# Two claim tables, and another way of reading the look-ups, in a product-key retrieval kernel

## The edit

- Two tables side by side, one for the claims of units 0 and 1, one for those of units 2 and 3. A look-up reads both (256 columns to a matmul, two picks to a PSUM bank, 8 groups to a unit in place of 4).
- `decide`: if the pick is alone in its own half's table, it takes the sum of the other half's; if not, its own half's rest alone counts.
- Units 2 and 3: mask and row sum are one VectorE step for each pick and table (`pick_out`), with no one-hot matrix of the second key half and nothing on ScalarE.
- Order: the look-ups of units 2 and 3 both lie in V unit 1, ahead of the posts of unit 2; `decide(3)` follows `lay_out(2)`.

```diff
@@ -85,6 +85,8 @@
 
 PICKS = UNITS * TOPK * P
 CLAIM = 2 * PICKS
+HALVES = 2
+LOOKS = TOPK // 2
 ABSENT = 1 << 20
 N_EXP = NKEY * NKEY
 
@@ -228,7 +230,7 @@
         hid_g = fixed("hid_g", [P, UNITS, TOPK])
         claims_at = at[0]
         claims = fixed("claims", [P, TOPK, NKEY])
-        table = fixed("table", [P, NKEY])
+        table = fixed("table", [P, HALVES, NKEY])
         gates = fixed("gates", [P, UNITS * TOPK])
         half_id = fixed("half_id", [P, UNITS, 2, TOPK])
         expert_v = fixed("expert_v", [P, UNITS, TOPK], U32)
@@ -237,7 +239,8 @@
 
 
         at[0] = uT_at
-        found = fixed("found", [P, 2, TOPK])
+        found = fixed("found", [P, HALVES, TOPK])
+        alone = fixed("alone", [P, TOPK])
         other = fixed("other", [P, TOPK])
         other_i = fixed("other_i", [P, 5, TOPK], U32)
         token = fixed("token", [P, TOPK])
@@ -665,8 +668,9 @@
                 pe.wait_ge(first_ready, unit + 1)
                 pe.wait_ge(claims_ready, unit + 1)
                 for k in range(TOPK):
-                    m = pe.matmul(sc[:, 0, 0:NKEY], hot_a[:, k, :], claims[:, k, :], start=unit == 0 and k == 0,
-                                  stop=unit == UNITS - 1 and k == TOPK - 1)
+                    c = NKEY * (unit // 2)
+                    m = pe.matmul(sc[:, 0, c:c + NKEY], hot_a[:, k, :], claims[:, k, :], start=unit % 2 == 0 and k == 0,
+                                  stop=unit % 2 == 1 and k == TOPK - 1)
                 m.then_inc(claimed, 1)
 
             def turn_first(unit):
@@ -682,19 +686,20 @@
                         m = pe.transpose(tr[:, group % 2, P * q:P * q + P], hot_a[:, 4 * group + q, :], ident)
                     m.then_inc(first_turned, 1)
 
-            def look_up(unit, lo=0, hi=4):
+            def look_up(unit, lo, hi):
 
                 pe.wait_ge(table_ready, 1)
                 for group in range(lo, hi):
-                    n = 4 * unit + group
+                    n = LOOKS * unit + group
                     if n < 2:
                         pe.wait_ge(ln_set, 8)
                     else:
                         pe.wait_ge(look_read, n - 1)
-                    pe.wait_ge(first_t_ready, n + 1)
-                    for q in range(4):
-                        m = pe.matmul(z[:, group % 2, P * q:P * q + P], hot_at[:, 4 * group + q, :], table[:, :],
-                                      start=True, stop=True)
+                    pe.wait_ge(first_t_ready, 4 * unit + group // 2 + 1)
+                    for q in range(2):
+                        c = HALVES * NKEY * q
+                        m = pe.matmul(z[:, group % 2, c:c + HALVES * NKEY], hot_at[:, 2 * group + q, :],
+                                      table[:, :, :].rearrange("p h b -> p (h b)"), start=True, stop=True)
                     m.then_inc(looked, 1)
 
             def post(unit):
@@ -724,18 +729,20 @@
             for unit in range(UNITS - 2, UNITS):
                 claim_experts(unit)
             turn_first(0)
-            look_up(0)
+            look_up(0, 0, LOOKS)
             post(0)
             for b in range(2):
                 pe.matmul(sc[:, b, :], alpha_i[:, :], x1[:, b, :], start=True, stop=False)
             beside = {
-                (0, 2): lambda: turn_first(1), (0, 3): lambda: look_up(1, 0, 2), (0, 6): lambda: look_up(1, 2, 3),
-                (0, 7): lambda: look_up(1, 3, 4), (0, 13): lambda: post(1),
-                (1, 2): lambda: turn_first(2), (1, 3): lambda: look_up(2, 0, 2), (1, 4): lambda: look_up(2, 2, 3),
-                (1, 5): lambda: look_up(2, 3, 4), (1, 10): lambda: post(2),
-                (1, 14): lambda: turn_first(3), (1, 15): lambda: look_up(3, 0, 2), (2, 0): lambda: look_up(3, 2, 3),
-                (2, 1): lambda: look_up(3, 3, 4), (2, 6): lambda: post(3),
+                (0, 0): lambda: turn_first(1), (0, 2): lambda: look_up(1, 0, 2), (0, 13): lambda: post(1),
+                (1, 0): lambda: turn_first(2), (1, 6): lambda: turn_first(3),
+                (1, 13): lambda: post(2), (2, 3): lambda: post(3),
             }
+            for group in range(2, LOOKS):
+                beside[0, 2 + group] = lambda group=group: look_up(1, group, group + 1)
+            for pair in range(LOOKS // 2):
+                beside[1, 1 + pair] = lambda pair=pair: look_up(2, 2 * pair, 2 * pair + 2)
+                beside[1, 7 + pair] = lambda pair=pair: look_up(3, 2 * pair, 2 * pair + 2)
             for unit in range(UNITS):
                 for k in range(TOPK):
                     if (unit, k) in beside:
@@ -887,24 +894,26 @@
                 for group in range(4):
                     act.wait_ge(first_turned, 4 * unit + group + 1)
                     if unit:
-                        act.wait_ge(looked, 4 * unit - 3 + group)
+                        act.wait_ge(looked, LOOKS * (unit - 1) + 2 * group + 2)
                     act.activation(hot_at[:, 4 * group:4 * group + 4, :].rearrange("p k s -> p (k s)"), tr[:, group % 2, :],
                                    ACT.Copy).then_inc(first_t_ready, 1)
 
             def sum_up(unit):
 
-                for group in range(4):
-                    act.wait_ge(look_cut, 4 * unit + group + 1)
-                    for q in range(4):
-                        k, c = 4 * group + q, P * q
-                        m = act.activation(z[:, group % 2, c:c + P], z[:, group % 2, c:c + P], ACT.Copy,
-                                           accum_out=found[:, unit % 2, k:k + 1])
+                for group in range(LOOKS):
+                    act.wait_ge(look_cut, LOOKS * unit + group + 1)
+                    for q in range(2):
+                        for half in range(HALVES):
+                            k, c = 2 * group + q, NKEY * (HALVES * q + half)
+                            m = act.activation(z[:, group % 2, c:c + NKEY], z[:, group % 2, c:c + NKEY], ACT.Copy,
+                                               accum_out=found[:, half, k:k + 1])
                     m.then_inc(look_read, 1)
 
             def table_out():
 
                 act.wait_ge(claimed, UNITS)
-                act.activation(table[:, :], sc[:, 0, 0:NKEY], ACT.Copy).then_inc(table_ready, 1)
+                act.activation(table[:, :, :].rearrange("p h b -> p (h b)"), sc[:, 0, 0:HALVES * NKEY], ACT.Copy)\
+                    .then_inc(table_ready, 1)
 
             unit_queries_out(0)
             for c in range(4):
@@ -931,7 +940,6 @@
             unit_gelu(3)
             for unit in range(2, UNITS):
                 first_out(unit)
-                sum_up(unit)
             act.activation(root_warm[:, :], con[:, 0:1], ACT.Sqrt)
             norm_root(2)
 
@@ -1230,21 +1238,42 @@
 
                 if unit == 0:
                     dve.wait_ge(claimed, UNITS)
+                elif unit < UNITS - 1:
+                    dve.wait_ge(posted, unit)
                 else:
-                    dve.wait_ge(posted, unit)
+                    dve.wait_ge(first_turned, 4 * unit)
                 one_hot(hot_a, unit, 0).then_inc(again_ready, 1)
-                link(one_hot(hot_b, unit, 1))
+                if unit < 2:
+                    link(one_hot(hot_b, unit, 1))
 
             def cut(unit, group):
 
-                dve.wait_ge(looked, 4 * unit + group + 1)
-                bank = z[:, group % 2, :].rearrange("p (q b) -> p q b", q=4)
-                dve.tensor_tensor(bank, bank, hot_b[:, 4 * group:4 * group + 4, :], ALU.mult).then_inc(look_cut, 1)
+                dve.wait_ge(looked, LOOKS * unit + group + 1)
+                bank = z[:, group % 2, :].rearrange("p (q h b) -> p q h b", q=2, h=HALVES)
+                dve.tensor_tensor(bank, bank, hot_b[:, 2 * group:2 * group + 2, :].unsqueeze(2)
+                                  .to_broadcast([P, 2, HALVES, NKEY]), ALU.mult).then_inc(look_cut, 1)
+
+            def pick_out(unit):
+
+                for group in range(LOOKS):
+                    dve.wait_ge(looked, LOOKS * unit + group + 1)
+                    for q in range(2):
+                        for half in range(HALVES):
+                            k, c = 2 * group + q, NKEY * (HALVES * q + half)
+                            bank = z[:, group % 2, c:c + NKEY]
+                            m = dve.scalar_tensor_tensor(out=bank, in0=con[:, K_COUNT:K_COUNT + NKEY],
+                                                         scalar=half_id[:, unit, 1, k:k + 1], in1=bank, op0=ALU.is_equal,
+                                                         op1=ALU.mult, accum_out=found[:, half, k:k + 1])
+                    m.then_inc(look_read, 1)
 
             def decide(unit):
 
-                dve.wait_ge(look_read, 4 * unit + 4)
-                link(dve.tensor_tensor(other[:, :], found[:, unit % 2, :], names(unit), ALU.subtract))
+                dve.wait_ge(look_read, LOOKS * (unit + 1))
+                mine, theirs = found[:, unit // 2, :], found[:, 1 - unit // 2, :]
```

(45 more changed lines are left out.)

## What the kernel has to compute

```python
N_KEYS, N_EXPERTS, PEER_HEADS, TOPK = 128, 128 * 128, 8, 16
def _peer_chunk(xc, w_peer_q, sub_keys_1, sub_keys_2, expert_u, expert_v):
    C = xc.shape[0]
    q = (xc @ w_peer_q).reshape(C, PEER_HEADS, 2, HALF_KEY)
    s1 = jnp.einsum('chd,nd->chn', q[:, :, 0], sub_keys_1)
    s2 = jnp.einsum('chd,nd->chn', q[:, :, 1], sub_keys_2)
    v1, i1 = lax.top_k(s1, TOPK)
    v2, i2 = lax.top_k(s2, TOPK)
    cand = (v1[..., :, None] + v2[..., None, :]).reshape(C, PEER_HEADS, TOPK * TOPK)
    cidx = (i1[..., :, None] * N_KEYS + i2[..., None, :]).reshape(C, PEER_HEADS, TOPK * TOPK)
    best, pos = lax.top_k(cand, TOPK)
    eidx = jnp.take_along_axis(cidx, pos, axis=-1).reshape(C, PEER_HEADS * TOPK)
    g = jax.nn.softmax(best, axis=-1).reshape(C, PEER_HEADS * TOPK)
    h = jnp.einsum('cd,ced->ce', xc, expert_u[eidx])
    a = jax.nn.gelu(h, approximate=False) * g
    return jnp.einsum('ce,ced->cd', a, expert_v[eidx])
```

## The kernel as it stood

| | before |
|---|---|
| three runs, us | 732.93, 732.97, 730.62 |
| the profiled execution, us | 732.25, its slowest core's span 730.5 |
| spans of the cores | 727.2 to 730.5 us, mean granted clock 0.861 to 0.873 |
| busy, slowest core | TensorE 488.4 us (67%), VectorE 362.0 (50%), GpSimd 212.7 (29%), ScalarE 84.7 (12%) |
| bytes moved by the core | 240.59 MB, mean 329 GB/s |
| chain that ended last | DMA 51%, VectorE 23%, TensorE 21% |

### One profiled run, no edit

The page is one execution under the profiler, slowest core; times in us unless marked ns, Lnnn a source line. Parts: engine busy times, 40 slices in busy tenths (PEclk is TensorE's granted clock), DMA queues, the critical chain, the costliest instruction groups (busy, mean ns, idle before and its releaser), DMA issues.

```text
span 730.5 us, 6368 instructions; the slowest of 8 cores (727.2 to 730.5 us)
## 1 busy us (share of the span) xinstructions
PE 488.4 (67%) x2508; PEld 204.3 (28%) x2508; DVE 362.0 (50%) x618; ACT 84.7 (12%) x267; POOL 212.7 (29%) x135
## 2 busy tenths in 40 slices
PE   3899999998665766597813035044375789997664
PEld 0122323343111212255603034040231434442111
DVE  0500497321100100239889999999975765570002
ACT  0000012543000010011010002100120012310000
POOL 0000000000000000004583547766887464554100
PEclk9899999999999999988966555556697699999998
DMA  8999999999999999999999999999999999999992
GB/s 241 340 342 348 333 341 327 345 341 340 342 336 339 344 339 339 335 336 344 336 341 337 340 340 334 335 343 337 328 343 337 336 330 336 336 340 336 337 331 91
DMA packets 35220, 240.59 MB, mean 329 GB/s; under 512 B 5288, under 2 KB 5544, under 8 KB 6092
## 3 DMA queue, kind: packets, MB, share of 16 engines
q0 software_dynamic: 18432, 124.09, 50.1%
q1 hardware_dynamic: 16758, 116.09, 47.1%
HBM read 249.78 MB, written 0.52 MB: 343 GB/s over the span
## 4 chain that ended last, share of the span: by engine, by line
DMA 51%; DVE 23%; PE 21%; issue 2%; POOL 1%; SPq 1%; ACT 0%; DVEq 0%; POOLq 0%
DMA ring<-weights 30%; DMA ring<-exp_v,expert_v 17%; DVE ring L1307 13%; PE z L415 6%; PE sc L750 5%; DMA ring<-exp_u,expert 4%; PE z L465 2%; DVE claims L1214 2%; DVE hot_a L1208 2%; PE yps L708 1%; PE z L468 1%; PE z L696 1%; PE sc L668 1%; PE tr L682 1%; PE yps L435 1%
## 5 line engine op out<-in xcount | busy, mean ns | idle before, releaser
L381 POOL DMA_INDIRECT ring<-exp_u,expert x64 | 118.7, 1854 | 281.8 <-DVE expert L1197 208.9
L750 PE MATMUL sc<-ring,spread 128*64 128x512 f32 x512 | 129.0, 638 | 50.6 <-DMA ring<-exp_v,expert_v 50.6
L1307 DVE SCALAR_TENSOR_TENSOR ring<-ring,x 128x2048 f32<-128x2048 f32 x64 | 143.7, 2289 | 19.2 <-DMA ring<-exp_u,expert 19.0
L385 POOL DMA_INDIRECT ring<-exp_v,expert_v x64 | 92.5, 1446 | 68.1 <-PE sc L750 49.9
L415 PE MATMUL z<-ring,xT 128*64 128x512 f32 x384 | 91.9, 610 | 19.4 <-DMA ring<-weights 19.3
L750 PEld LDWEIGHTS sc<-ring,spread 128*64 128x64 f32 x512 | 34.1, 143 | 134.0 <-DMA ring<-exp_v,expert_v 82.7
L668 PE MATMUL sc<-claims,hot_a 128*128 128x128 f32 x128 | 21.2, 343 | 56.2 <-DVE claims L1214 56.2
L415 PEld LDWEIGHTS z<-ring,xT 128*64 128x64 f32 x384 | 25.0, 138 | 72.4 <-issue 38.2
L415 PE MATMUL z<-ring,mT 128*64 128x512 f32 x128 | 31.0, 604 | 16.1 <-DMA ring<-weights 15.4
L708 PE MATMUL yps<-posts,hot_a 128*128 128x64 f32 x128 | 21.7, 350 | 28.2 <-DVE posts L1279 28.2
L668 PEld LDWEIGHTS sc<-claims,hot_a 128*128 128x128 f32 x128 | 20.5, 256 | 57.1 <-issue 57.1
(11 more groups left out here) (252 smaller groups left out, 525.1 us busy)
## 6 DMA issues: line engine op xcount, KB each, us to landing
ring<-weights SPq DMA_DIRECT2D x108, 1024.0 KB, 33.4
xT<-x_t SPq DMA_DIRECT2D x1, 1152.0 KB, 11.7
ring<-exp_u,expert POOLq DMA_INDIRECT x64, 24.1
ring<-exp_v,expert_v POOLq DMA_INDIRECT x64, 31.7
out<-y SPq DMA_DIRECT2D x2, 256.0 KB, 2.7
xT<-x_t SPq DMA_DIRECT2D x1, 384.0 KB, 3.3
par<-params SPq DMA_DIRECT2D x1, 272.0 KB, 14.1
con<-consts SPq DMA_DIRECT2D x1, 172.0 KB
```

Source lines behind the costliest of these rows:

```text
L381: pool.indirect_dma_start(ring[n % RING][:, :], None, exp_u, bass.IndirectOffsetOnAxis(ap=expert[:, unit, k:k + 1], axis=0)).then_inc(gath ...
L385: pool.indirect_dma_start(ring[n % RING][:, :], None, exp_v, bass.IndirectOffsetOnAxis(ap=expert_v[:, unit, k:k + 1], axis=0), bounds_chec ...
L750: m = pe.matmul(sc[T * e:T * e + T, b, :], spread[:, unit, k, :], w[:, c:c + B], start=False, stop=last)
L1307: dve.scalar_tensor_tensor(out=row, in0=row, scalar=1.0, in1=x2[:].rearrange("p c f -> p (c f)"), op0=ALU.mult, op1=ALU.mult, accum_out=hi ...
```

## Forecast, written ahead of the run

The prediction took transfers to bound the retrieval half: 732.9 us before, less 4.9 for skipped rows, plus 0.8 for TensorE ending together with the transfers, gives 728.8 us, with a range of 725.5 to 733.5.

## Timing with the edit

The edit saved 0.72% of the run time.

| | before | after |
|---|---|---|
| median of all runs, us | 732.52 | 727.80 |
| lowest and highest, us | 730.62, 733.09 | 724.64, 738.27 |
| ratio to before | 1 | 0.9928 (95% interval 0.9910 to 0.9946) |
| bytes by the gathers' queue, mean of the 8 cores, MB | 123.90 | 121.94 |

By the ratio the kernel became faster by 0.72%, or 5.3 us (4.0 to 6.6). The forecast was 728.8 us with a range of 725.5 to 733.5.

The account below looks back on a forecast made before the run.

Parts of the forecast that it names:

- Transfers bound the kernel: Retrieval half: DMA share 9 tenths in every slice from the second to the last but one, rate near 340 GB/s.
- 205 more rows skipped: V row gathers: two tables also shed rows of experts picked three or four times, 1.7 MB, 4.9 us less.
- Look-ups 8 us a unit: Look-ups at double width: 8 us a unit in place of 4.4.
- the new reader 10 us a unit: VectorE in units 2 and 3: 32 short steps replace the 2.28 us mask and the cuts, 10 us a unit.
- V unit 2's first tile 20 us later: All look-ups of units 2 and 3 in V unit 1 put TensorE there near 654 us instead of 634.
- TensorE ends near 714 us: End of span: 32 tiles of 1.76 us and one 3.7 us post end just when the shorter DMA stream would.
- some ten tiles stand queued: V tile chain: a tile lands 29.3 us after its issue, so a late consumer costs nothing at once.
- the forecast's 0.8 us: End of span: TensorE finishing together with the DMA stream eats perhaps 0.8 us of the gain.
- The rival: Look-up round trip over 2 us a group: first tile another 20 us later, about 738 us; chance of slower 0.10.

## Looking back

### Why the prediction was right

The main cause, shown: the change skips 1.96 MB of V rows on the mean of the cores (123.90 MB before, 121.94 after, 239 rows of 8 KB), and transfers bound the kernel. In the kernel before, every core's DMA share was 0.98 to 1.01 in each 20 us from 560 to 700 us. With the whole change in place but the old set of skipped rows, the kernel took 733.05 us, 1.000 of the time before (0.9979 to 1.0021), against 0.9928 (0.9910 to 0.9946) for the change. With the old code and one constant altered so that 3.41 MB are left out (416 rows that the result needs, all picks in units 0 and 2 of experts picked three times), it took 0.9847 of the time before, 11.2 us less or 3.3 us for 1 MB (2.9 to 3.7). By that price 1.96 MB are 6.4 us, by the rate of 340 GB/s 5.8; measured were 5.3 (4.0 to 6.6).

Step by step:

- Transfers bound the kernel. Right: on core 0 before, the DMA share was 0.98 to 1.01 in every stretch from 140 to 700 us, at 324 to 343 GB/s. The Trainium skill (DMA: Bandwidth & Descriptors, section Specifications) puts the limit of HBM for one core at about 358 GB/s; this trace agrees, as 340 is 95% of that.
- 205 more rows skipped, 1.7 MB, 4.9 us. The mechanism was right, the size too small: 239 rows, 1.96 MB, 5.8 us at the same rate. The forecast took 17% over the 175 rows that random picks give (three quarters of 207 triples, three rows for every four fourfold picks), for uneven picking; the traces show 37%. From the 416 rows that were left out with all picks of triples in two of the four units, about 277 triples are estimated, a third more than 207. The rows skipped before were no guide to this: there were as many as random picks give, 1,236 on the slowest core against 1,240.
- Look-ups 8 us a unit, the new reader 10 us a unit, V unit 2's first tile 20 us later, at 654 us. Close: 7.7 us, 8.6 us, and near 650 us (635.5 us before on the same core).
- TensorE ends near 714 us, together with the transfers, which eats 0.8 us (a size for which no working was given). This step failed. TensorE had caught up: the last V tile was used at 714.92 us, at once when it landed, 28.39 us after the issue of its gather. The lateness showed elsewhere, in the middle: no slot of the ring came free for 8.7 us, while TensorE waited for the posts of unit 2, multiplied them in 5.14 us and used the next V tile, partly at the lower clock level. The DMA share of that core fell to 0.87 between 640 and 660 us. With the whole change but the bytes of before, the gap in the issues was 8.6 us and the share 0.99. The forecast had called a late consumer harmless ("some ten tiles stand queued") and hadn't asked whether that holds for a shorter stream.
- What such gaps cost is about a microsecond, as far as the traces tell. By the shares of their queues, the transfer engines of the four undisturbed cores stood idle for 20.4 us of the span on the mean, where these cores had 19.3 before (an estimate, as a share is given to 0.1%). That is near the forecast's 0.8 us, but at another place, so the agreement is luck. The forecast gain of 4.1 us came from bytes that were 0.9 us too few and from this loss; 5.3 was measured.
- The rival, a look-up round trip so slow that TensorE ends the span, was a matter of 2 us a group and didn't come: a group took 0.96 us on TensorE and 1.1 us on VectorE, side by side.

Reading the look-ups in one VectorE step wasn't what helped: with the mask and the row sums of before in units 2 and 3 the kernel took 0.9919 (0.9898 to 0.9940) of the time before. Nor was the new order of units 2 and 3: with the old one it took 0.9949 (0.9931 to 0.9967), with no gap in the middle (a share of 0.99), and wasn't faster for that. Whether the new order gives a microsecond stays open.

### What to carry to other kernels

Where the DMA share is 9 tenths in every slice, count bytes first: a megabyte less was worth about 3 us here, and 15 us more busy time of TensorE and of VectorE beside it (507.0 and 376.7 us on one core, with the bytes of before, where it had been 491.7 and 361.9) cost nothing within 1.5 us. Test such a claim by keeping every instruction of the change and giving back only the bytes, as the kernel that filled both tables alike did. And a slack read from the old trace ("the queue is deep enough") belongs to the old stream: a shorter stream can run the same queue dry.

### What the runs showed of the hardware

- A gathered row whose index is out of bounds stays as a packet under 512 B (257 more of them for 256 rows skipped), and costs nothing visible: 1 MB skipped gave 3.3 us (2.9 to 3.7), the full transfer time at 340 GB/s being 2.9.
- The page's line of HBM bytes doesn't follow skipped rows; it reads 249.78 MB in the kernel before, after, and in all four experiments, among them the one that skips 416 rows more:

```profile
HBM read 249.78 MB, written 0.52 MB: 346 GB/s over the span
```

The line of the gathers' queue does follow them (123.90, 121.94 and 120.49 MB on the mean of the cores, before, after and with 416 rows more skipped).
- The granted clock of TensorE differed between executions of like code, and the time didn't follow. From 140 to 380 us, where the change touches nothing, core 0 had 0.95 before and 0.82 after, with TensorE busy for 167.2 and 196.6 us of the 240, and moved 340 GB/s in both. The fastest run of the changed kernel, 724.64 us, had 0.810 to 0.824 on all eight cores; one with 0.859 to 0.866 on four of them took 728.51.
- The clock can differ between cores of one execution at the same place in the program. With the whole change but the bytes of before, core 0 had 0.58 from 640 to 645 us and multiplied the posts of unit 2 in 5.0 us; core 1 had 1.00 and took 3.7. The gaps between two gathers around it were 8.61 and 5.65 us, and the DMA share was 0.99 and 1.00, so here too nothing of it reached the transfers.
